# A diffusion backbone layer: the parameter transfer is cut in two, and the second weight tile moves ahead of the last adaLN quarter

**Profiler page.** The page is one execution under the profiler, slowest core; times in us unless marked ns, Lnnn a source line. Parts: engine busy times, 40 slices in busy tenths (PEclk is TensorE's granted clock), DMA queues, the critical chain, the costliest instruction groups (busy, mean ns, idle before and its releaser), DMA issues.

```text
span 613.4 us, 8537 instructions; the slowest of 8 cores (604.8 to 613.4 us)
## 1 busy us (share of the span) xinstructions
PE 556.2 (91%) x3118; PEld 494.8 (81%) x3118; DVE 482.3 (79%) x913; ACT 319.5 (52%) x518; POOL 316.9 (52%) x203
## 2 busy tenths in 40 slices
PE   5679999999997998789599399999999999999992
PEld 3259789968997898787477199999999999999981
DVE  0642799999878899999897758867777687676876
ACT  2132656249787987697921734444445444444441
POOL 0025689917584144115002685665765666657465
PEclk9998999979998999898799789999999999999996
DMA  8989995212231345352838223444344443543321
GB/s 237 333 272 294 316 264 187 107 36 105 105 137 37 105 139 170 104 173 69 282 130 289 69 93 115 137 156 152 110 167 137 139 146 129 167 143 118 123 103 69
DMA packets 23482, 94.53 MB, mean 154 GB/s; under 512 B 2704, under 2 KB 2832, under 8 KB 21136
## 3 DMA queue, kind: packets, MB, share of 16 engines
q1 hardware_dynamic: 22432, 90.31, 45.2%
q10 hardware_dynamic: 1008, 3.67, 1.8%
HBM read 92.92 MB, written 1.05 MB: 153 GB/s over the span
## 4 chain that ended last, share of the span: by engine, by line
PE 56%; DVE 23%; ACT 8%; DMA 6%; issue 3%; POOL 2%; SPq 1%; POOLq 0%; DVEq 0%; ACTq 0%
PE ps L560 42%; PE ps L788 8%; DMA work<-w_ada 4%; DVE work L1578 4%; DVE work L1243 4%; PE ps L685 3%; DVE work L1286 3%; DMA work<-w_up 2%; DVE work L1276 2%; ACT work L915 2%; PE ps L614 2%; DVE work L1272 2%; ACT work L908 2%; DVE work L1435 1%; POOL ring L1653 1%
## 5 line engine op out<-in xcount | busy, mean ns | idle before, releaser
L1653 POOL TENSOR_TENSOR ring<-work,ring 128x1024 fp32r<-128x1024 f32 x82 | 196.7, 2411 | 215.4 <-ACT ring L845 149.9
L560 PE MATMUL ps<-x,ring 128*128 128x384 f32 (+1 forms) x1344 | 248.1, 344 | 6.3 <-POOL ring L1653 3.4
L560 PEld LDWEIGHTS ps<-x,ring 128*128 128x128 f32 x1344 | 241.8, 192 | 13.4 <-issue 8.0
L1578 DVE SCALAR_TENSOR_TENSOR work<-ps,work 128x252 f32<-128x252 f32 (+1 forms) x352 | 167.2, 480 | 56.8 <-ACT work L1089 46.4
L560 PE MATMUL ps<-x,keep 128*128 128x260 f32 (+2 forms) x864 | 117.3, 297 | 7.8 <-DVE work L1243 7.1
L560 PEld LDWEIGHTS ps<-x,keep 128*128 128x128 f32 x864 | 114.3, 195 | 9.9 <-issue 8.8
L845 ACT ACTIVATE ring<-work 128x1024 fp32r<-128x1024 f32 x82 | 86.2, 1052 | 37.0 <-DMA work<-w_mix 15.5
L1674 POOL TENSOR_SCALAR work<-work,mod 128x260 f32<-128x260 f32 x64 | 58.1, 922 | 55.9 <-DMA work<-x_slot 55.9
L1089 ACT ACTIVATE work<-ps,work 128x256 f32<-128x256 f32 x44 | 24.9, 566 | 79.9 <-PE ps L560 79.9
L1230 DVE SCALAR_TENSOR_TENSOR work<-ps,pars,work 128x384 f32<-128x384 f32 x100 | 55.2, 608 | 0.8
L788 PE MATMUL ps<-ring,x 128*128 128x512 f32 x216 | 52.6, 392 | 0.0
(11 more groups left out here) (179 smaller groups left out, 536.6 us busy)
## 6 DMA issues: line engine op xcount, KB each, us to landing
work<-w_up SPq DMA_DIRECT2D x44, 512.0 KB, 4.2
work<-w_ada SPq DMA_DIRECT2D x32, 512.0 KB, 9.1
work<-w_mix SPq DMA_DIRECT2D x24, 512.0 KB, 7.8
work<-w_down SPq DMA_DIRECT2D x22, 512.0 KB, 3.3
work<-x_slot SPq DMA_DIRECT2D x8, 1040.0 KB, 6.6
work<-w_ada SPq DMA_DIRECT2D x8, 1024.0 KB, 19.2
work<-gate ACTq DMA_DIRECT2D x7, 512.0 KB, 3.8
work<-rows SPq DMA_DIRECT2D x2, 1024.0 KB, 7.3
```

What stands on the lines that cost most here:

```text
L560: mm = pe.matmul(dst, w[:, a, k * P:(k + 1) * P], x[:, b, k, lo:lo + n], start=k == 0 and i == 0, stop=k == KT - 1 and i == 2)
L1578: v.scalar_tensor_tensor(out=part, in0=z_of(p, s)[:, dr:dr + OWN // GRID_W, at:at + w], scalar=tap_w[:, p, s, k:k + 1], in1=part, op0=ALU. ...
L1653: g.tensor_tensor(hi[:, 1], land[LAND_OF[i]], hi[:, 0].bitcast(F32), ALU.subtract)\
```

**Old kernel.**

| what | before |
|---|---|
| median of 3 runs | 615.83 us |
| profiled execution: its time, its span | 615.33 us, 613.4 us |
| spans of the 8 cores | 604.8 to 613.4 us |
| PE busy | 556.2 us (91%) |
| DVE busy | 482.3 us (79%) |
| ACT busy, POOL busy | 319.5 us, 316.9 us (52% each) |
| the parameters' transfer | 667.5 KB, 12.2 us from issue to landing |
| first two quarters' `w_ada` pieces | 1024.0 KB each |

**Reference program.**

```python
silu_c, silu_cc = silu(c), silu(c_ctx)[None, :]
sh1, sc1, g1, sh2, sc2, g2 = split(silu_c @ w_ada + b_ada, 6)
csh1, csc1, ... = split(silu_cc @ w_ada + b_ada, 6)
def mixer(h_lat, h_ctx):                 # h = x * (1 + sc1) + sh1
    cv, cg, rx, rg = split(h_lat @ w_in, [512, 1024, 1536])
    u = dwconv1d(cv * sigmoid(cg), conv_w, conv_b)        # 31 taps
    y_cv = silu(layer_norm(u, conv_ln_g, conv_ln_b))
    y_rg = (rglru_forward(rx) + rglru_backward(rx)) * gelu(rg)
    return concat([y_cv, y_rg]) @ w_out
x = layer_norm(alpha * x + g1 * mixer(...))
x = layer_norm(alpha * x + g2 * conv_ffn(x * (1 + sc2) + sh2))
```

**Modification.** The parameter array is laid out anew, so that what is needed first (the adaLN bias, `row_sum`, the edge masks of the window, the parameters of the recurrence: 496 of 1335 columns, 248 KB) lies ahead. Only this is loaded after the first quarter of `w_ada`; the remaining 419.5 KB (839 columns) are loaded after the third weight tile. The transfer of the second weight tile is issued ahead of the last quarter's. ScalarE's list has the second part of the window ahead of `chunk_rows(2)`, and the rounding of the second weight tile ahead of `chunk_rows(3)`. The halving of `conv_w` is done by VectorE after the window instead of before it, and GpSimd's `modulate` waits for the second transfer.

```diff
-for _name, _n in (("b_ada", 6 * KT), ("unit", NPAR_SETS * GT * U_N), ("conv", GT * CONV_K), ("conv_b", GT),
+for _name, _n in (("b_ada", 6 * KT), ("row_sum", 2), ("real_l", EDGE), ("real_r", EDGE),
+                  ("unit", NPAR_SETS * GT * U_N), ("conv", GT * CONV_K), ("conv_b", GT),
                   ("cln_g", GT), ("cln_b", GT), ("ln1_g", KT), ("ln1_b", KT), ("start", 3 * NS),
-                  ("from_f", NS + 1), ("from_b", 2), ("real_l", EDGE), ("real_r", EDGE),
-                  ("real_s", (NB - 1) * SMASK), ("ident", P), ("row_sum", 2)):
+                  ("from_f", NS + 1), ("from_b", 2), ("real_s", (NB - 1) * SMASK), ("ident", P)):
...
+EARLY_PAR = COLS["conv"][0]
...
                 if i == 0:
-                    s.dma_start(pars[:], par).then_inc(par_in, 16)
+                    s.dma_start(pars[:, :EARLY_PAR], par[:, :EARLY_PAR]).then_inc(par_in, 16)
...
                     s.dma_start(x_raw[WINDOW][:, ks], x_win[:, ks]).then_inc(win_in[h], 16)
-            weights(1)
+                    if h == 1:
+                        weights(1)
             weights(2)
+            s.wait_ge(c_in, 16)
+            s.dma_start(pars[:, EARLY_PAR:], par[:, EARLY_PAR:]).then_inc(c_in, 16)
             ada(0)
...
             window_high(0)
+            window_high(1)
             chunk_rows(2)
             high(0)
-            window_high(1)
             window_high(2)
+            high(1)
             chunk_rows(3)
-            high(1)
             window_high(3)
...
-            link(prep, v.tensor_scalar(conv_w, conv_w, 0.5, None, ALU.mult))
...
+            v.wait_ge(c_in, 32)
+            link(prep, v.tensor_scalar(conv_w, conv_w, 0.5, None, ALU.mult))
...
                 g.wait_ge(mod_ready, 3 * N_CHUNK)
+                g.wait_ge(c_in, 32)
```

More of the change, by code:

```diff
@@ L1162, in _ @@
             link(prep, v.tensor_scalar(th_scale[:], acc, 4.0, None, ALU.mult))
-            assert count[prep] == PREP_END
             x, masks = x_raw[WINDOW], ((0, real_l), (WCOLS - EDGE, real_r))
@@ L1190, in _ @@
                                     ALU.subtract).then_inc(win_lo, 1)
+            v.wait_ge(c_in, 32)
+            link(prep, v.tensor_scalar(conv_w, conv_w, 0.5, None, ALU.mult))
+            assert count[prep] == PREP_END
             def x_parts(q):
```

**Outcome.** The kernel needs nearly the same time, 0.25% less.

The changed kernel takes 613.89 us (median of 13 runs) where the kernel before, run beside it, takes 615.53 us: a ratio of 0.9975, 95% interval 0.9965 to 0.9985, that is 1.5 us less (0.9 to 2.2 us). The slowest core's span went from 613.4 to 612.1 us, the median of the eight from 611.2 to 610.1 us. Some executions of every kernel are some per cent longer, with the cores of one die at a lower clock; the ratios and their intervals leave these out, the median times count them.

The account below looks back on a forecast made before the run. Transfers at some 330 GB/s were taken to bound the kernel until about 41 us. Of 1.7 us gained at the long run, 1 to 1.5 us shift VectorE, about 1.3 us reach the end: 614.5 us, range 612.0 to 616.5.

Parts of the forecast that it names:

- The bytes: Transfers ahead of the last adaLN quarter: 92 KB more net, at 330 GB/s 0.3 us later for that quarter.
- The last quarter is the last thing that TensorE waits for: Head, until about 41 us: the last adaLN quarter's transfer limits TensorE, so its 0.3 us delay carries over to its products.
- The second tile ahead of the last quarter: Second weight tile's rounding and remainder made before 43 us; TensorE's long run starts near 44.9 instead of 46.56, 1.7 us gained.
- The long run goes on without a gap: TensorE's run of products after the last adaLN quarter: once begun, it continues without a gap for a long while.
- VectorE's convolution 1 to 1.5 us sooner, through the sixth tile: Third tile's remainder some 1.5 us sooner, so the sixth tile's transfer is issued sooner; VectorE's convolution shifts 1 to 1.5 us.
- This start carries the gain to the end: VectorE, busy almost without idle time from its convolution to about 155 us, passes its shift on: about 1.3 us at the end.

**Why the prediction was right in its result and wrong in two of its steps.**

The prediction was 614.5 us, in 612.0 to 616.5; measured were 613.89 us and 1.5 us of gain where 1.3 were forecast. That the two lie so close is in part luck: a gain sized too small and a loss left out offset each other.

**The main cause.** The time fell by 1.5 us (ratio 0.9975, 0.9965 to 0.9985) because TensorE gets to the stretch after the head 1.1 us sooner: its first row products (16 products with later rows of `w_ada`, behind the first four weight tiles) start at 61.39 us instead of 62.50 (medians of the eight cores). Up to 122 us it then goes on almost without a wait, and the lead is still 1.1 us there (121.67 against 122.80). TensorE's last wait ahead of the ConvFFN, from which every core needs 259.4 to 260.9 us to its end, ends at 349.8 us instead of 351.3, on the latest core at 352.1 instead of 353.3. The long run itself, the 78 products behind the last adaLN quarter, starts 3.0 us sooner, 43.51 against 46.50; 1.9 us of that is gone at the row products. These steps are read from one execution of each kernel, and the clock changes the lead in between, so that the link from the row products to the end is inferred, not shown. How much of the time each half of the change brings isn't shown either. With the parameters split alone, the weight tile in its old place, the row products start at 61.38 us, as with both halves, but the changed kernel profiled once more had 60.74. The times don't decide it: the split alone gave 0.9968 (0.9937 to 1.0000), the moved tile alone 0.9987 (0.9960 to 1.0014).

**The bytes: right.** The step was that 92 KB net more ahead of the last adaLN quarter delay it by 0.3 us, by the queue's 330 GB/s. It landed at 40.4 us against 40.2. With the parameters in one transfer again it landed at 41.6, and with the tile behind it again at 38.95, 1.2 us later and 1.45 us sooner; 419.5 and 512 KB at 330 GB/s are 1.3 and 1.55 us.

**"The last quarter is the last thing that TensorE waits for": wrong.** The step took the 0.3 us over to the end of its products, 42.8 us. They ended 0.9 us sooner, 41.53 against 42.41. In the kernel before, the last quarter had landed at 40.2 us, 2.2 us before its products ended. They stood in TensorE's fixed order behind 12 products of the first tile, which ended at 40.21 us on the slowest core and set the start; only one core of eight waited for the quarter itself, 0.87 us. Those 12 began at 35.71 us and begin now at 34.72 on the slowest core, as the quarters before came sooner; half of the last quarter's products then run at 39.10 us, before the second half lands. Now six of eight cores wait for that half, and the products end 1.1 us behind its landing, of which the eight products with it take 1.07. That the transfer was busy up to 41 us was taken for proof that it was the limit.

**The second tile ahead of the last quarter: right in mechanism, too small in size.** Its remainder was ready before TensorE wanted it, and the long run started right behind the turn of the last rows. The forecast was 44.9 us, 1.7 gained; it was 43.5 us, 3.0 gained, and the products of the last quarter, which ended 1.2 us sooner than the step above had them, are most of the difference. The two parts alone gave 1.36 us (parameters) and 1.66 us (tile).

**The long run goes on without a gap: wrong.** The forecast took it that the run of 78 products would go on as before once it had begun. It held in the kernel before, on seven of eight cores, because the run began late. Begun at 43.56 us it runs into the fourth weight tile, whose landing hardly moved (medians 50.4 against 50.65 us), after 30 products. ScalarE stands in front of that tile with the tanh behind it that frees TensorE's next bank, and TensorE waits 0.6 to 3.8 us, depending on the core, 2.58 us on the slowest. With the tanh moved ahead of that tile's rounding the wait fell to 0.51 us, on the four cores that had a full clock. With this and the convolution's copy both moved ahead, the row products started 1.6 us sooner than in the changed kernel beside it and the time went from 0.9976 (0.9963 to 0.9988) to 0.9955 (0.9942 to 0.9969) of the kernel before; the intervals overlap, so that this gain is likely, not shown. This loss offset the gain that the forecast had undersized, so that the sum came out near.

**VectorE's convolution 1 to 1.5 us sooner, through the sixth tile: right.** The third tile's remainder is ready 2.3 us sooner (1.5 were forecast), the sixth tile is issued at 49.95 us against 52.23 on the slowest core, lands 1.2 us sooner (medians 60.5 against 61.7), and the convolution starts 1.15 us sooner.

**This start carries the gain to the end: not borne out.** The forecast derived its 1.3 us at the end from VectorE's shift. With ScalarE's copy for the convolution moved ahead, so that VectorE started 4.0 us sooner than in the changed kernel, it waited 6.19 us for its second group on the slowest core, the context's taps came at 147.9 us against 147.5, and TensorE was where it had been at 122 us (121.65 against 121.67). The time was 613.78 us, that of the changed kernel; its ratio of 0.9941 (0.9910 to 0.9972) leaves a gain open. TensorE's path up to 122 us doesn't hang on VectorE's start: it takes 60.3 us from the row products on, whether the convolution started at 53.2 us or at 63.8.

**What stays open.** How much each of the two starts is worth by itself at the end: the run with TensorE's pause alone removed gave 0.9971 (0.9942 to 1.0000), which doesn't decide. And why the lead of the median core, 3.0 us near 295 us, is 1.5 us again near 350. That it grows at all behind 122 us begins with the clock: from 122 to 142 us six cores had 0.83 before and three after (32 products of one kind took 13.1 us at 0.83 and 12.3 us at 0.91 on core 0), and in the changed kernel profiled once more four cores had 1.00 there, so nothing shows that the change brings it.

**What to carry to other kernels.**

When a transfer is busy until shortly before an engine's work, compare its landing with the end of that work: here they lay 2.2 us apart, while the products that needed the last half of the transfer take 1.07 us, and an in-order list, not the transfer, was the limit. When the start of a gapless run is brought forward, the slack of each later input shrinks by as much; check the first input whose landing does not move, and what else stands behind the wait for it in another engine's list. An instruction that frees a buffer for the busiest engine belongs ahead of one that waits for a transfer not needed yet.

**What was not expected of the hardware.**

**A pause can cost more than its length.** In the kernel before TensorE paused for about 2.0 us ahead of the long run on every core, and on 6 of 8 the granted clock then fell to 0.50, 1.2 GHz, for about 3 us; the run of 78 products took 16.6 us there and 15.0 us on a core whose clock stayed at 1.00. With both of ScalarE's steps moved the pauses were between 0.5 and 2.4 us, and no core's clock fell between 44 and 64 us, nor, on the core that paused for 2.4 us, in the 8 us behind that pause. The length alone doesn't decide it: in the kernel with one parameter transfer, four cores paused for 2.4 to 2.9 us without a drop. The Trainium skill ("TensorE: Matmul & The Clock Gate", section "HAM oscillation") describes the same pattern, TensorE put back to half its clock after it idled and cold at the start of its next burst; the traces here agree that the half clock follows a pause, with 7 products in 2 us at 0.50 against 12 or 13 at 1.00, but here it set in anywhere between 0.6 us ahead of the burst's first product and 1.3 us behind it.

**VectorE stood still while GpSimd worked.** On the slowest core of the kernel before, timeline:

```profile
...
44.16 2.34 POOL L1653 TENSOR_TENSOR ring<-work,ring 128x1024 fp32r<-128x1024 f32 x1 [8.51 <-ACT ring L845]
...
44.96 1.57 DVE L1177 TENSOR_SCALAR mod<-mod 128x4 f32<-128x4 f32 x1
...
```

and after the change, where GpSimd was idle at that moment (the slowest core):

```profile
...
44.07 0.17 DVE L1179 TENSOR_SCALAR mod<-mod 128x4 f32<-128x4 f32 x1
...
```

The same instruction took 1.57 us and ended 0.03 us after GpSimd's subtraction, against 0.17 us; it was 1.54 to 1.59 us on all eight cores before and 0.17 us on all eight after. The Trainium skill ("SBUF — State Buffer", section "SBUF: two separate sides") says that the two engines share a pair of ports, that VectorE needs it only in a two-port mode or with two inputs in SBUF, and that whichever of the two starts first holds it for its whole instruction while the other is blocked; these rows agree with it. By making the tile's remainder earlier the change also took 1.4 us out of the last quarter's modulation, which the third tile's rounding stands behind in ScalarE's list.
